# State-space products of 64 weight columns on alternating column groups, with the head turns written out

**Trace summary.** How to read it: one execution, slowest core, us unless ns; L and a number is a source line. 1 busy time by engine, 2 the same in 40 slices (tenths; PEclk the granted TensorE clock), 3 DMA queues, 4 the chain that set the end, 5 groups by cost and what they waited for, 6 DMA issues and landing times.

```text
span 1396.5 us, 24607 instructions
## 1 busy us (share of the span) xinstructions
PE 1383.7 (99%) x8936; PEld 1252.0 (90%) x8936; DVE 897.2 (64%) x1315; ACT 660.8 (47%) x933; POOL 53.1 (4%) x27
## 2 busy tenths in 40 slices
PE   9999999999999999999999999999999999999998
PEld 8999999999999999887888888888888888888897
DVE  6687766677567667567666676666666656545445
ACT  5556456465463644346444444444444453334332
POOL 1000201202011000000000000000000000000000
PEclk9999999999999999999999999999999999999999
DMA  8556434344354676662655555555555565555563
GB/s 285 184 190 185 140 120 149 125 137 145 121 162 139 210 237 229 200 237 84 209 189 194 184 180 201 186 192 187 192 185 190 193 245 194 183 193 183 168 207 106
DMA packets 80710, 252.80 MB, mean 181 GB/s; under 512 B 17697, under 2 KB 17953, under 8 KB 80545
## 3 DMA queue, kind: packets, MB, share of 16 engines
q1 hardware_dynamic: 80672, 252.31, 54.4%
HBM read 248.08 MB, written 2.10 MB: 179 GB/s over the span
## 4 chain that ended last, share of the span: by engine, by line
PE 95%; DVE 2%; ACT 1%; DMA 1%; issue 0%; SPq 0%; DVEq 0%; ACTq 0%
PE ps L870 23%; PE ps L873 12%; PE ps L859 9%; PE ps L860 9%; PE ps L861 9%; PE ps L884 9%; PE ps L883 9%; PE ps L882 9%; PE ps L1003 1%; PE ps L993 1%; PE ps L1029 1%; PE ps L1030 1%; DVE wlo L444 1%; PE ps L1015 1%; DMA raw<-slabs 1%; PE ps L1016 1%
## 5 line engine op out<-in xcount | busy, mean ns | idle before, releaser
L444 DVE TENSOR_TENSOR wlo<-raw,whi 128x1024 fp32r<-128x1024 f32 x434 | 527.0, 1223 | 281.1 <-ACT whi L481 280.3
L481 ACT ACTIVATE whi<-raw 128x1024 fp32r<-128x1024 f32 x450 | 475.2, 1058 | 488.1 <-PE ps L884 184.7
L870 PE MATMUL ps<-hT,whi 128*128 128x512 f32 x1376 | 477.1, 390 | 0.0
L873 PE MATMUL ps<-hT,wlo 128*128 128x256 f32 x1376 | 388.0, 282 | 0.0
L870 PEld LDWEIGHTS ps<-hT,whi 128*128 128x128 f32 x1376 | 258.2, 188 | 54.1
L873 PEld LDWEIGHTS ps<-hT,wlo 128*128 128x128 f32 x1376 | 260.1, 189 | 0.0
L859 PE MATMUL ps<-xT,whi 128*128 128x256 f32 x784 | 224.7, 287 | 2.5 <-DVE wlo L444 2.4
L860 PE MATMUL ps<-xT,whi 128*128 128x256 f32 x784 | 219.1, 279 | 0.0
L861 PE MATMUL ps<-xT,wlo 128*128 128x256 f32 x784 | 218.8, 279 | 0.0
L859 PEld LDWEIGHTS ps<-xT,whi 128*128 128x128 f32 x784 | 147.5, 188 | 4.0 <-DVE wlo L444 2.8
L860 PEld LDWEIGHTS ps<-xT,whi 128*128 128x128 f32 x784 | 147.5, 188 | 0.4
(11 more groups left out here) (267 smaller groups left out, 1570.0 us busy)
## 6 DMA issues: line engine op xcount, KB each, us to landing
raw<-slabs SPq DMA_DIRECT2D x450, 512.0 KB, 3.3
xrow<-x SPq DMA_DIRECT2D x4, 512.0 KB, 6.4
rows<-x SPq DMA_DIRECT2D x4, 512.0 KB, 6.3
gb<-ln_rows SPq DMA_DIRECT2D x4, 512.0 KB, 6.7
eraw<-slabs SPq DMA_DIRECT2D x4, 512.0 KB, 5.9
gb<-ln_rows SPq DMA_DIRECT2D x1, 2048.0 KB, 7.6
out<-rows SPq DMA_DIRECT2D x8, 256.0 KB, 2.7
u<-ustage SPq DMA_DIRECT2D x16, 64.0 KB, 3.6
```

The costliest lines, as they stand in the source:

```text
L444: unit.tensor_tensor(wlo[:, s, :], raw[:, s, :], whi[:, s, :].bitcast(F32), ALU.subtract).then_inc(done, 1 + empty_after)
L481: nc.scalar.activation(whi[:, s, :], raw[:, s, :], ACT.Copy).then_inc(hi_ready, 1 + empty + first)
L870: mm(ps[:, bank, :], hi, src[:, kt].rearrange("p a t -> p (a t)"), start=(first and n == 0), stop=False)
L873: ins = mm(ps[:, bank, TOK:512], lo, src[:, kt, 0, :], start=False, stop=done)
```

**Timings so far.**

- median of 3 runs: 1397.79 us
- profiled execution, its span: 1398.35 us, 1396.5 us
- TensorE matmul, weight load busy: 1383.7 us (99%), 1252.0 us (90%)
- VectorE, ScalarE busy: 897.2 us (64%), 660.8 us (47%)
- granted TensorE clock: 0.999
- head turn from 134.50 to 223.00 us: span: 88.50 us
- ... matmul, VectorE, ScalarE busy in it: 88.36, 61.14, 47.25 us
- weight load of L993 (32 columns), median: 110 ns
- weight load of L1003 (128 columns), median: 192 ns

**Computes.**

```python
D_MODEL, SEQ = 2048, 256
SSM_GROUP, SSM_WIDTH, SSM_GROUPS, SSM_STATE = 16, 1024, 64, 64

def s5_scan(u, lam_re, lam_im, log_dt, b_re, b_im, c_re, c_im, d_skip):
    ...
    bu_re = jnp.einsum('bsgp,gnp->bsgn', u32, bbar_re)
    bu_im = jnp.einsum('bsgp,gnp->bsgn', u32, bbar_im)
    ...
    _, _, st_re, st_im = lax.associative_scan(combine, (a_re, a_im, bu_re, bu_im), axis=1)
    y = (jnp.einsum('bsgn,gpn->bsgp', st_re, c_re.astype(f32))
         - jnp.einsum('bsgn,gpn->bsgp', st_im, c_im.astype(f32))
         + d_skip.astype(f32) * u32)
    return y.reshape(bsz, seq, SSM_WIDTH).astype(u.dtype)
...
z = h @ w_in[l]
u_ssm, c_q, c_kv, k_rope_raw, gate_logits = jnp.split(z, split_at, axis=-1)
```

**Modification.** The loop over the four head turns becomes four copies in the program, so that semaphore counts and the address of `u4` are constants there. `kernels` goes through the same 16 products in another order, in which each product is on the other column group than the one before. In `b_product` and `y_product` each product of 128 weight columns becomes two of 64, which write the lower and the upper half of the partitions in turn. The arithmetic stays float32.

```diff
-            with pe.Fori(0, HG) as i:
-                v0 = i * HEAD_PER + HEAD0
+            for i in range(HG):
...
                 def kernels():
...
-                    for n in range(PT):
-                        g = n // 4
+                    for m in range(PT // 2):
                         for c in range(2):
-                            ins = mm(ps[32 * g:32 * g + 32, YP, (n % 4) * P:(n % 4 + 1) * P], wpad[:, c, n, P - 32:P],
-                                     ca[:, c, n, :], start=(c == 0), stop=(c == 1))
+                            for g in range(2):
+                                n = 4 * g + m
+                                ins = mm(ps[32 * g:32 * g + 32, YP, m * P:(m + 1) * P], wpad[:, c, n, P - 32:P],
+                                         ca[:, c, n, :], start=(c == 0), stop=(c == 1))
...
                 def b_product():
...
                     for n in range(PT):
                         for c in range(2):
-                            ins = mm(ps[:, BU + c, n * NC:(n + 1) * NC], wb[:, c, n, :],
-                                     u4[:, bass.ds(i * PT + n, 1), 0:NC].rearrange("p a k -> p (a k)"), start=True, stop=True)
+                            for g in range(2):
+                                half = slice(64 * g, 64 * g + 64)
+                                ins = mm(ps[half, BU + c, n * NC:(n + 1) * NC], wb[:, c, n, half],
+                                         u4[:, i * PT + n, 0:NC], start=True, stop=True)
...
                 def y_product():
...
-                        o_ = ps[:, YP, n * NC:(n + 1) * NC]
-                        mm(o_, kmat[:, n, :], u4[:, bass.ds(i * PT + n, 1), 1:NC + 1].rearrange("p a k -> p (a k)"),
-                           start=True, stop=False)
-                        mm(o_, ca[:, 0, n, :], prod[:, 1, n * NC:(n + 1) * NC], start=False, stop=False)
-                        ins = mm(o_, ca[:, 1, n, :], prod[:, 3, n * NC:(n + 1) * NC], start=False, stop=True)
+                        for q, (weight, moving) in enumerate((
+                                (kmat[:, n, :], u4[:, i * PT + n, 1:NC + 1]),
+                                (ca[:, 0, n, :], prod[:, 1, n * NC:(n + 1) * NC]),
+                                (ca[:, 1, n, :], prod[:, 3, n * NC:(n + 1) * NC]))):
+                            for h in range(2):
+                                half = slice(64 * h, 64 * h + 64)
+                                ins = mm(ps[half, YP, n * NC:(n + 1) * NC], weight[:, half], moving,
+                                         start=(q == 0), stop=(q == 2))
```

**Outcome.** Run time went down by 1.4%.

The kernel after takes 1377.9 us (median of four runs, 1377.3 to 1378.82) against 1397.72 us before: a ratio of 0.9859, with a 95% interval of 0.9842 to 0.9876, so 19.8 us faster. The profiled spans are 1375.8 and 1396.5 us.

A forecast was written before the change was run, and what follows sets the result against it. TensorE was taken to bound the four head turns. Kernels 1.5 plus wide products 2.8 minus entries 0.7 gave 3.6 us a turn, 14 us in all, so 1383 us was forecast, range 1371 to 1397.

The forecast's parts named there:

- the deciding question: Kernels, input and output products: whether matmuls on different column groups run side by side; neighbouring groups were taken to overlap.
- TensorE bounds the head turns: Four head turns: TensorE busy for 88.36 us of each turn's 88.50, VectorE having 61.14 us of work there.
- The few tenths: Head turns: VectorE's slack absorbs a shorter turn, less a few tenths.
- The wide products are spaced by their weight loads: Input and output products before: loads space them, as 64 moving columns are half the kernels' at a similar spacing.
- The kernels, 1.5 us a turn expected: Kernels block: alternating column groups at every product nearly halves it, from 3.2 to 1.7 us a turn.
- The two wide products, 2.8 us a turn expected: Input and output products: 9.1 us a turn becomes 6.3, between full overlap at 4.6 and none near 9.
- Entries into the narrow shape: Head turns: some three more entries, each showing 0.2 to 0.37 us idle before, cost about 0.7 us a turn.
- Narrow loads in a row at 80 ns each: Input and output products: 160 serial 64-column loads take 12.8 us instead of 9.1, ending about 1409 us; slower had chance 0.10.
- The loop, priced at nothing: Head turns: removing the loop and dynamic addresses gains nothing, as no idle time is charged to them.

**Why the prediction was right, and which of its sizes were off.**

- **The main cause, forecast as the deciding question.** The gain of 19.8 us is that matmuls on different column groups, that is on different parts of the array's 128 weight columns, run side by side. With all products of one column group put before those of the other, and the kernels back in their old order, the time was 1401.57 us instead of 1377.9, and each 64-column matmul took 58 ns instead of 31 to 32. With only the order of the kernels changed in the kernel before, those went from 3.20 to 1.87 us a turn and the time from 1397.86 to 1392.61 us. The Trainium skill, "TensorE: Matmul & The Clock Gate", section "Part 3: Packing small matmuls — row/col tiling", says that several matmuls can run at once in one array when they stand on different tiles, and gives 2.38 times for three products on three column groups. The traces here agree that they run at once, with 1.8 times (58 / 32) for two groups of 64 columns.
- **How it could be read beforehand.** The trace of before had one change of column group a turn inside the kernels, with 8 matmuls in flight in 0.2 us. The prediction set this against 10 or 11 in the stretches of 0.8 us around it, which are four times as long and so prove little; the 4 or 5 in stretches of 0.2 us inside one group are what bears the reading out. That one irregularity carried the prediction, and after the change stretches of 0.2 us held 8 to 10.
- **TensorE bounds the head turns.** This held: 83.20 of 83.43 us of a turn are TensorE's after the change, and its waits for VectorE's low parts came to 2.0 us of the run (2.4 before). The time saved in the blocks became time of the kernel: 5.10, 5.01 and 4.94 us in the first three turns, and 20.2 of the 20.7 us of the span up to the fourth output product. The few tenths that VectorE's side was expected to take back lie within the 0.17 to 0.3 us a turn of all that grew between the blocks.
- **The wide products are spaced by their weight loads.** This was read from their moving data, which have half the columns of those of the kernels at a similar spacing. It held: with the halves one after the other, matmuls with the same 64 moving columns and half the weight columns took 58 ns, half of the 112 to 116 before.
- **The kernels, 1.5 us a turn expected.** They gave 1.33: they ended at 1.87 us rather than 1.7. The 3.20 us that were to be halved held the overlap at the change of group already. Inside a group the starts are 109 ns apart in the trace, which for 32 matmuls would be 3.5 us, and half of that is 1.75.
- **The two wide products, 2.8 us a turn expected: the term that was mis-sized.** A middle between full overlap (4.6 us) and none (9) had been taken, 6.3 us. They took 4.96 us (2.01 and 2.95) and gave 3.94 us. The overlap is full: in the middle of the output product twelve matmuls on two halves take 0.35 us, and with the halves one after the other six take as long.
- **Entries into the narrow shape, 0.7 us a turn expected for three more: too much.** The stretches between the blocks grew by 0.17 us in the first turn and by about 0.3 in the second and third. The estimate came from 0.2 to 0.37 us of idle time, which was misread. It stands at the weight loads and mostly does not reach the matmuls; the 0.37 is at the entry of the kernels, but the 0.2 is at the full-width input product behind them, where the kernel before left the narrow shape. Both are the same after the change (1.5 us over four entries of the kernels, 0.8 over four of the input product). The Trainium skill, "TensorEngine Tiling (Array Packing)", section "Key Properties", says that a change of tiling mode drains TensorE. The trace agrees that such a change costs time, though little: the first 64-column matmul of the output product starts 0.21 us after the last full-width one, where 0.12 is usual.
- **Narrow loads in a row at 80 ns each, the way to a slower kernel.** With the two halves one after the other a matmul took 58 ns. That kernel was slower by 0.27%: in its first turn the two products took 0.36 us more and the stretches behind them 0.32. It stayed far from the 1409 us given to this case.
- **The loop, priced at nothing.** It did cost nothing. With the four turns written out and nothing else changed, the kernel took 1398.19 us against 1397.86, a ratio of 1.0002 (0.9992 to 1.0011).

In sum 3.6 us a turn had been forecast and 5.1 came, the difference being 1.1 us more from the wide products and 0.5 us less lost at the entries, with 0.2 us less from the kernels. The 1377.9 us lie inside the range of 1371 to 1397, 5 us below the forecast of 1383.

**What to carry to other kernels.**

Where TensorE bounds a stretch and its float32 products are short, order them so that consecutive ones write different column groups, at every product and not once a block: the same 32 matmuls went from 3.20 to 1.87 us by their order alone. A full-width product whose 64 columns of moving data cannot cover the load of its 128 weight columns is worth splitting into two halves that alternate (in the input product 116 ns for one matmul became 63 for the two that replace it); splitting without alternating is a loss (0.27% here). Before doing it, look in the trace for a place where the group happens to change already, and count the matmuls in flight there and in stretches of the same length around it.

**What was not expected of the hardware.**

Two column groups over the same 128 rows overlap their weight loads as well as their matmuls. In the kernel after, the loads of the input product last 138 ns each, yet 64 matmuls with a load each pass in 2.02 us, and the groups of the weight loads (busy time, mean ns of one, idle before) show 256 in 7.8 us, 30 ns each; with the halves one after the other the same loads take 14.5 us, 57 ns each. First the kernel after, then the one with the halves in sequence:

```profile
L1005 PEld LDWEIGHTS ps<-u,wb 128*64 128x64 f32 x256 | 7.8, 138 | 0.8 <-issue 0.8
```

```profile
L1004 PEld LDWEIGHTS ps<-u,wb 128*64 128x64 f32 x256 | 14.5, 138 | 0.8 <-issue 0.8
```

Neither half slows the other: in the middle of the block the matmuls start in twos, one on each half 6 or 7 ns apart, and the twos follow each other at 58 ns, the distance of neighbours on one half alone; the 63 ns are this with the start and the end of the block. What sets the 58 ns within one half was not tried. The load of its 64 weight columns remains possible, and so do its 64 moving columns, for which 55 ns is an estimate from the 109 ns of the kernels' 128. Whether it is the columns of the array or the partitions they write that must differ cannot be told here, since the two go together in every run.

TensorE also starts a matmul on the other column group before its turn in the program. With the halves in sequence, the first matmul of the upper half started while three of the lower half, which stand before it, had yet to start; the kernels before the change did the same at their change of group. In neither place did it reach further, and beyond that reach the order in the program decides.
